# Another order for the stick-breaking loop, and a value projection that goes chunk by chunk

**Profile.** One profiled execution on the slowest core, in us unless ns is written; L12 is line 12 of the kernel. 1 busy time (PEld: TensorE's weight loads), 2 busy tenths in 40 slices (PEclk: granted clock), 3 DMA queues, 4 the chain that ended last, 5 costly groups with the idle time before them and its releaser, 6 DMA issues.

```text
span 1897.6 us, 22987 instructions
## 1 busy us (share of the span) xinstructions
PE 1866.9 (98%) x8794; PEld 1539.9 (81%) x8794; DVE 775.9 (41%) x719; ACT 642.0 (34%) x878; POOL 850.2 (45%) x396
## 2 busy tenths in 40 slices
PE   8999999999999999999999999999999999999998
PEld 6888888898888888888888888888766788888887
DVE  7442044524654421345323430435566454412343
ACT  5532232336443222223332221323456332222323
POOL 4443444563444434435534444444535344444532
PEclk9999999999999999999999999999999999999999
DMA  5322322352232233223323323323300123233222
GB/s 178 111 78 86 124 89 73 104 168 66 73 111 89 83 95 110 89 85 96 106 89 91 102 83 110 100 75 93 114 29 23 45 90 109 72 105 111 88 71 84
DMA packets 216925, 175.57 MB, mean 93 GB/s; under 512 B 3166, under 2 KB 215980, under 8 KB 216876
## 3 DMA queue, kind: packets, MB, share of 16 engines
q1 hardware_dynamic: 216876, 174.90, 29.7%
HBM read 172.79 MB, written 2.10 MB: 92 GB/s over the span
## 4 chain that ended last, share of the span: by engine, by line
PE 93%; DVE 3%; issue 1%; ACT 1%; POOL 1%; DMA 0%; SPq 0%; DVEq 0%; ACTq 0%
PE ps L484 30%; PE ps L486 29%; PE ps L485 29%; PE ps L670 1%; PE ps L665 1%; PE ps L752 1%; PE ps L634 0%; DVE ssq L1195 0%; DMA x_in<-in_x_dram 0%; PE ps L645 0%; PE ps L654 0%; PE ps L807 0%; DVE t_up L1195 0%; POOL w_lo L427 0%; ACT w_hi L907 0%
## 5 line engine op out<-in xcount | busy, mean ns | idle before, releaser
L427 POOL TENSOR_TENSOR w_lo<-raw,w_hi 128x1024 fp32r<-128x1024 f32 (+2 forms) x362 | 811.5, 2262 | 979.3 <-ACT w_hi L907 979.3
L907 ACT ACTIVATE w_hi<-raw 128x1024 fp32r<-128x1024 f32 (+2 forms) x362 | 329.6, 958 | 932.6 <-PE ps L486 926.3
L484 PE MATMUL ps<-u_hi,w_hi 128*128 128x512 f32 x1584 | 620.9, 392 | 3.8 <-DVE u_lo L1446 2.9
L486 PE MATMUL ps<-u_hi,w_lo 128*128 128x512 f32 x1584 | 617.0, 390 | 0.0
L485 PE MATMUL ps<-u_lo,w_hi 128*128 128x512 f32 x1584 | 617.0, 390 | 0.0
L484 PEld LDWEIGHTS ps<-u_hi,w_hi 128*128 128x128 f32 x1584 | 297.7, 188 | 68.4 <-issue 4.2
L486 PEld LDWEIGHTS ps<-u_hi,w_lo 128*128 128x128 f32 x1584 | 297.6, 188 | 62.2
L485 PEld LDWEIGHTS ps<-u_lo,w_hi 128*128 128x128 f32 x1584 | 297.7, 188 | 61.7 <-issue 1.0
L484 PE MATMUL ps<-mid_hi,w_hi 128*128 128x512 f32 x704 | 275.0, 391 | 0.9 <-DVE mid_lo L1195 0.9
L485 PE MATMUL ps<-mid_lo,w_hi 128*128 128x512 f32 x704 | 274.0, 389 | 0.0
L486 PE MATMUL ps<-mid_hi,w_lo 128*128 128x512 f32 x704 | 274.0, 389 | 0.0
(11 more groups left out here) (191 smaller groups left out, 1367.4 us busy)
## 6 DMA issues: line engine op xcount, KB each, us to landing
raw<-in_ffn_w_up_dram SPq DMA_DIRECT2D x44, 1024.0 KB, 5.3
raw<-in_ffn_w_gate_dram SPq DMA_DIRECT2D x43, 1024.0 KB, 5.3
raw<-in_ffn_w_down_dram SPq DMA_DIRECT2D x32, 768.0 KB, 4.6
raw<-in_ffn_w_down_dram SPq DMA_DIRECT2D x32, 640.0 KB, 4.3
raw<-in_a_w_in_dram SPq DMA_DIRECT2D x7, 1024.0 KB, 5.3
raw<-in_w_kv_dram SPq DMA_DIRECT2D x6, 1024.0 KB, 5.0
raw<-in_w_mem_kv_dram SPq DMA_DIRECT2D x4, 1024.0 KB, 5.1
raw<-in_a_w_out_dram SPq DMA_DIRECT2D x4, 1024.0 KB, 5.2
```

What stands on the lines that cost most here:

```text
L427: nc.gpsimd.tensor_tensor(w_lo[:, n % 2, part], raw[:, n % 2, part], w_hi[:, n % 2, part].bitcast(F32), ALU.subtract).then_inc(s_wlo, 1)
L484: nc.tensor.matmul(dst, s_hi, m_hi_, start=first, stop=False)
L486: return nc.tensor.matmul(dst, s_lo, m_hi_, start=False, stop=last)
L907: nc.scalar.activation(w_hi[:, n % 2, part], raw[:, n % 2, part], ACT.Copy).then_inc(s_whi, 1)
```

**Old kernel.**

| what | value |
|---|---|
| median of 3 runs | 1900.7 us (1899.99 to 1902.66) |
| the profiled execution: time, span | 1899.37 us, 1897.6 us |
| TensorE matmul busy | 1866.9 us, 98% of the span |
| VectorE, ScalarE, GpSimd busy | 775.9, 642.0, 850.2 us |
| mean granted TensorE clock | 0.997 |
| chain of work that ended last | TensorE 93%, VectorE 3%, issue 1%, ScalarE 1%, GpSimd 1% |

**Computes.**

```python
# shared K and V, from the stream after layer 0
kv = rms_norm(x, kv_norm) @ w_kv                  # (512, 1024) @ (1024, 1536)
...
# stick-breaking attention, 12 heads of 64, for a block of 128 queries
z = einsum('bqhd,bkhd->bhqk', qi, k) * scale
causal = key_pos[None, :] < qpos[:, None]
log_beta = log_sigmoid(z)
log_one_minus = where(causal, log_sigmoid(-z), 0.0)
suffix = cumsum(log_one_minus, axis=3, reverse=True) - log_one_minus
a = where(causal, exp(log_beta + suffix), 0.0)
y = einsum('bhqk,bkhd->bqhd', a, v)
...
x = x + 0.5 * (silu(h @ w_gate) * (h @ w_up)) @ w_down   # h = rms_norm(x, gain)
```

**Change tried.** It reorders the loop on all four engines. On TensorE an iteration now makes scores A of the next pair first, then the sums of A with the high halves ahead of the low ones, the sums of B, half of the values of the pair before, scores B of the next pair around the other half, B's sums into A, the sums of C and the next scores C. ScalarE finishes B before A; VectorE takes the absolute values of A and B of the next pair earlier and that of C last; the weight unit that was split inside the loop is split behind it. Apart from the loop, the last unit of the value projection runs over the feature chunks outermost, so that ScalarE may overwrite an input chunk when TensorE has done with it, and the sum of squares in the memory stage stands one projection later.

```diff
--- before.py
+++ after.py
@@ -248,7 +248,7 @@
 
         s_raw = [sem("s_raw0"), sem("s_raw1")]
         s_whi, s_wlo = sem("s_whi"), sem("s_wlo")
-        s_unit, s_evac = sem("s_unit"), sem("s_evac")
+        s_unit, s_evac, s_chunk = sem("s_unit"), sem("s_evac"), sem("s_chunk")
 
         s_uhi, s_ulo = sem("s_uhi"), sem("s_ulo")
         s_sq, s_acc = sem("s_sq"), sem("s_acc")
@@ -454,12 +454,10 @@
             sb_low(B_, 0)
             for c in range(PAIRS):
                 sb_low(C_, c)
-                if c == 2:
-                    lo_until(PLAN.b_out + 1, PLAN.b_out + 2)
                 if c + 1 < PAIRS:
                     sb_low(A_, c + 1)
                     sb_low(B_, c + 1)
-            lo_until(PLAN.b_out + 2, PLAN.total)
+            lo_until(PLAN.b_out + 1, PLAN.total)
 
         def nothing():
             pass
@@ -521,6 +519,24 @@
                 last.then_inc(s_unit, 1)
                 steps[3]()
 
+            def unit_by_chunk(n, o_hi, o_lo):
+
+                weights(n, 0)
+                wh, wl = whi_v(n, DK), wlo_v(n, DK)
+                for k in range(DK):
+                    if k == DK // 2:
+                        second_half(n, 0)
+                    for t in range(TT):
+                        dst = ps[:, bank(n) + t // 2, t % 2 * UC:(t % 2 + 1) * UC]
+                        toks = slice(t * P, (t + 1) * P)
+                        for term, (o, w) in enumerate(((o_hi, wh), (o_hi, wl), (o_lo, wh))):
+                            last = nc.tensor.matmul(dst, o[:, k, toks], w[:, k, :],
+                                                    start=k == 0 and t % 2 == 0 and term == 0,
+                                                    stop=k == DK - 1 and term == 2, skip_group_check=True)
+                    if k < DK - 1:
+                        last.then_inc(s_chunk, 1)
+                last.then_inc(s_unit, 1)
+
             def u_ready(event):
                 def ready(k):
                     if event == 0 and k + 3 < DK:
@@ -550,7 +566,7 @@
                         unit_T(gu, 0, u_hi, u_lo, ready=u_ready(event),
                                steps=(nothing, nothing, nothing, nothing if norm == 0 else sums))
                         unit_T(gu + 1, 0, u_hi, u_lo,
-                               steps=(sums, nothing, other_gains, nothing) if norm == 0 else NO_STEPS)
+                               steps=(nothing, sums, other_gains, nothing) if norm == 0 else NO_STEPS)
                         first = 2
                     with pe.Fori(0, (f - first) // 2) as j:
                         i = j * 2
@@ -616,9 +632,9 @@
             pe.wait_ge(s_m_lo, DK)
             for l in range(2):
                 unit_T(PLAN.mem + 2 * l, 0, m_hi, m_lo, width=NM)
+                unit_N(PLAN.mem + 2 * l + 1, m_hi, m_lo, tiles=MT)
                 if l == 0:
                     sum_squares(N_MIX[0], True)
-                unit_N(PLAN.mem + 2 * l + 1, m_hi, m_lo, tiles=MT)
 
 
             def mem_scores(l, h):
@@ -669,10 +685,18 @@
 
                 return nc.tensor.matmul(dst, w, m, start=False, stop=True, skip_group_check=True)
 
-            def both_low(dst, w, x, c, heads, cols):
-
-                sb_add(dst, w, sp_hi[x][c % 2][:, heads, cols])
+            def add_high(dst, w, x, c, heads, cols):
+
+                return sb_add(dst, w, sp_hi[x][c % 2][:, heads, cols])
+
+            def add_low(dst, w, x, c, heads, cols):
+
                 return sb_add(dst, w, sp_lo[x][c % 2][:, heads, cols])
+
+            def add_both(dst, w, x, c, heads, cols):
+
+                add_high(dst, w, x, c, heads, cols)
+                return add_low(dst, w, x, c, heads, cols)
 
             def sb_scores_a(c):
                 if c >= 2:
@@ -713,45 +737,54 @@
 
             def sb_sums_a(c):
                 z = ps_of(A_, c)
+                pe.wait_ge(s_sphi[A_], c + 1)
+                for e in range(2):
+                    add_high(z[:, e, :], tri_r[:], A_, c, e, WHOLE)
+                    add_high(z[:, e, 2 * P:3 * P], minus_r[:], A_, c, e, BLOCK3)
                 pe.wait_ge(s_splo[A_], c + 1)
                 for e in range(2):
-                    both_low(z[:, e, :], tri_r[:], A_, c, e, WHOLE)
-                    both_low(z[:, e, 2 * P:3 * P], minus_r[:], A_, c, e, BLOCK3)
+                    add_low(z[:, e, :], tri_r[:], A_, c, e, WHOLE)
+                    add_low(z[:, e, 2 * P:3 * P], minus_r[:], A_, c, e, BLOCK3)
+
+            def sb_sums_b(c):
                 pe.wait_ge(s_splo[B_], c + 1)
+                add_both(ps_b, tri_r[:], B_, c, WHOLE, WHOLE)
+                last = add_both(ps_b[:, :, P:], minus_r[:], A_, c, WHOLE, BLOCK3)
+                last.then_inc(s_tri[B_], 1)
+
+            def sb_sums_b_on_a(c):
+                z = ps_of(A_, c)
                 for e in range(2):
-                    last = both_low(z[:, e, P:3 * P], minus_r[:], B_, c, e, WHOLE)
+                    last = add_both(z[:, e, P:3 * P], minus_r[:], B_, c, e, WHOLE)
                 last.then_inc(s_tri[A_], 1)
-
-            def sb_sums_b(c):
-                both_low(ps_b, tri_r[:], B_, c, WHOLE, WHOLE)
-                last = both_low(ps_b[:, :, P:], minus_r[:], A_, c, WHOLE, BLOCK3)
-                last.then_inc(s_tri[B_], 1)
 
             def sb_sums_c(c):
 
                 pe.wait_ge(s_sp[C_], c + 1)
                 z = ps_of(C_, c)
                 for e in range(2):
-                    both_low(z[:, e, P:], minus_r[:], A_, c, e, BLOCK1)
-                    both_low(z[:, e, 2 * P:], minus_r[:], B_, c, e, WHOLE)
-                    both_low(z[:, e, 3 * P:], minus_r[:], A_, c, e, BLOCK3)
+                    add_both(z[:, e, P:], minus_r[:], A_, c, e, BLOCK1)
+                    add_both(z[:, e, 2 * P:], minus_r[:], B_, c, e, WHOLE)
+                    add_both(z[:, e, 3 * P:], minus_r[:], A_, c, e, BLOCK3)
                 pe.wait_ge(s_splo[C_], c + 1)
                 for e in range(2):
-                    last = both_low(z[:, e, :], tri_r[:], C_, c, e, WHOLE)
+                    last = add_both(z[:, e, :], tri_r[:], C_, c, e, WHOLE)
                 last.then_inc(s_tri[C_], 1)
 
-            def sb_values(c):
+            def sb_values(c, blocks):
                 for x in (A_, B_, C_):
                     pe.wait_ge(s_a[x], c + 1)
                 if c:
                     pe.wait_ge(s_bylo, c)
 
-                for j, (x, cols) in enumerate(((C_, WHOLE), (A_, BLOCK1), (B_, WHOLE), (A_, BLOCK3))):
+                for j in blocks:
+                    x, cols = ((C_, WHOLE), (A_, BLOCK1), (B_, WHOLE), (A_, BLOCK3))[j]
                     for e in range(2):
                         h = 2 * c + e
                         last = nc.tensor.matmul(ps_y[e * HD:(e + 1) * HD, j * P:], vB[:, j, h * HD:(h + 1) * HD],
                                                 aT[x][c % 2][:, e, cols], start=j == 0, stop=j == TT - 1)
-                last.then_inc(s_bv, 1)
+                if j == TT - 1:
+                    last.then_inc(s_bv, 1)
 
             def mem_steps(l):
 
@@ -837,8 +870,9 @@
             unit_T(n, 0, u_hi, u_lo, ready=u_ready(U_KV), steps=(nothing, nothing, nothing, lambda: sum_squares(N_KV, True)))
             unit_T(n + 1, 0, u_hi, u_lo)
             unit_T(n + 2, 0, u_hi, u_lo)
-            for c in range(3):
+            for c in range(2):
                 unit_N(n + 3 + c, u_hi, u_lo)
+            unit_by_chunk(n + 5, u_hi, u_lo)
             ffn(1, 0, PLAN.ffn[1][0])
 
             n = PLAN.b_in
@@ -849,27 +883,33 @@
 
             sb_scores_c(0)
             mem_values(1, MH - 1)
-            pe.wait_ge(s_pylo, 2 * MH)
-            for c in range(PAIRS - 1):
+            for c in range(PAIRS):
+                if 0 < c < PAIRS - 1:
+                    sb_scores_a(c + 1)
                 sb_sums_a(c)
-                sb_scores_a(c + 1)
                 sb_sums_b(c)
+                if c == 0:
+                    pe.wait_ge(s_pylo, 2 * MH)
+                    sb_scores_a(1)
                 if c:
-                    sb_values(c - 1)
-                sb_scores_b(c + 1, 0)
-                sb_scores_c(c + 1)
-                sb_scores_b(c + 1, 1)
-                sb_sums_c(c)
-            sb_sums_a(PAIRS - 1)
-            sb_sums_b(PAIRS - 1)
-            sb_values(PAIRS - 2)
+                    sb_values(c - 1, (0, 1))
+                if c + 1 < PAIRS:
+                    sb_scores_b(c + 1, 0)
+                if c:
+                    sb_values(c - 1, (2, 3))
+                if c + 1 < PAIRS:
+                    sb_scores_b(c + 1, 1)
+                sb_sums_b_on_a(c)
+                if c + 1 < PAIRS:
+                    sb_sums_c(c)
+                    sb_scores_c(c + 1)
 
             def y_ready_b(k):
                 if k < GK:
                     pe.wait_ge(s_bylo, k + 1)
 
             pe.wait_ge(s_a[C_], PAIRS - 1)
-            out_proj(PLAN.b_out, y_ready_b, (lambda: sb_sums_c(PAIRS - 1), lambda: sb_values(PAIRS - 1), nothing, nothing))
```

(36 more changed lines are left out.)

**Forecast.** The prediction took the kernel as bound by TensorE nearly everywhere, so only its waits could be won: 1900.7 - 6.5 + 1.5 - 2.9 - 0.5 = 1892.3 us, range 1887 to 1898 us.

**Outcome.** The kernel now needs 0.66% less time.

The changed kernel takes 1887.64 us (median of 4 runs, 1887.17 to 1888.33) against 1900.85 us (4 runs, 1899.99 to 1902.66) for the kernel before. The ratio is 0.9934, 95% interval 0.9922 to 0.9945: 0.66% faster, some 12.5 us. I had forecast 1892.3 us, range 1887 to 1898 us. The profiled execution has a span of 1886.1 us (before: 1897.6), TensorE is busy for 1865.7 us of it (before: 1866.9), and the mean granted clock is 0.999 (before: 0.997).

What follows compares the result with a forecast made beforehand.

Steps and rivals of the forecast that it cites:

- The forecast's terms for them: Gains forecast: 5.0 us for the reordered loop, 2.9 us at the value projection's end, 0.5 us net in the memory stage.
- I count the 6.5 us as gone: Stick-breaking loop: TensorE's waits for low halves, 3.5 us for block 2's logarithms (B) and 3.0 us for A, all go.
- The new wait in the first pair: Loop's first pair: TensorE reaches C's own sums before GpSimd's 2.37 us subtraction ends; estimated 1.5 us, once.
- The reason given for A's wait: Loop: both low-half waits arise because the B tile finishes late, its steps sitting behind others in each engine's order.
- adds B's sums into A at the end of the iteration: Loop: with earlier scores A and B before C, this gives each low half most of an iteration to arrive; 6.5 us.
- the 2.9 us of waits for the new input chunks: Value projection's end: chunk by chunk, seven of eight are free before the projection ends, so all 2.9 us go.
- 0.5 us net: Memory stage: moved sum hides about half of 2.4 us of waits, but roots and inverse come later before next weights.
- The clock was left out: Loop stretch with granted clock 0.89, 13.19 of 15 us busy: a fuller TensorE may avoid it; not counted.

**Why the prediction was right or wrong.**

The forecast was 1892.3 us, a gain of 8.4 us over 1900.7; measured were 1887.64 us, 0.66% less than before (ratio 0.9934), which lies 0.6 us inside the lower end of the range, 1887 us. The direction and the main mechanism were right: TensorE sets the end, no matmul was added, and what goes are its waits. The gain is made of three parts that add up. With the reordered loop alone the kernel took 1894.73 us (ratio 0.997), with the chunked value projection alone 1895.93 us (0.9979), with the two moved sums of squares alone 1896.91 us (0.998), all against 1900.14 us. The forecast's terms for them were 5.0, 2.9 and 0.5 us; 5.7, 4.0 and 3.8 us were measured by the ratios, so every term was too small.

**The main cause: in the loop TensorE no longer waits for the low halves.** Before, it waited 3.5 us for B's and 3.0 us for A's, and 1.6 us for two other things (the last memory output and B's exponential). After, it waits 2.8 us in the loop: 2.0 us in the first pair (0.35 for B's low half, 0.28 for C's sum, 1.35 for C's low half) and 0.74 us in the last, for B's low half. The pairs between went from 12.95 us with 1.03 us of wait in each (the period with the weight unit out of the way) to 12.04 to 12.06 us with none. The step "I count the 6.5 us as gone" was nearly right as a sum: 1.1 us of it stayed, 0.35 us in the first pair and 0.74 us in the last.

**The new wait in the first pair had the size that was forecast, but not by its working.** I estimated 1.5 us, because VectorE takes A's absolute value (1.22 us) ahead of C's sum; the trace shows 1.35 us at that place. The order is the cause, but not through the 1.22 us. VectorE idled to 1401.60, 1.93 us after C's logarithm was ready (1399.67), because TensorE had not yet made the scores A that stood first in VectorE's list. Without that idle time C's low half would have ended at about 1405.2 us, before TensorE came to it at 1405.84, and there would have been no wait, by an estimate from these rows. That the 1.5 us came out is luck.

**The reason given for A's wait was half wrong.** I put both waits down to the order of the tiles. But 1.81 of the 3.0 us stood behind a weight unit that held GpSimd for 5.16 us inside the loop. With this unit moved alone the kernel took 1898.95 us (ratio 0.9993, interval 0.9984 to 1.0002): A's wait fell by 1.8 us and B's rose by 1.0 us, since the pair that had been held by the weights now met the wait that every other pair had. A wait that is removed uncovers the next one of its pair. The rest of the waits went only with the new order of the tiles.

**The orders of ScalarE and VectorE alone bring nothing.** With ScalarE's and VectorE's new order and TensorE's old one the kernel took 1922.36 us, 1.2% more than before: TensorE waited 7.4 us for A's exponential and 8.1 us for A's low half. With B's sums into A put back early in the changed kernel, the wait for B's low half stayed at 1.1 us and the loop grew by only 1.4 us. So the forecast's "adds B's sums into A at the end of the iteration" was not what removed the wait for B; what is left of the reason is where the scores stand. The last pair of the changed kernel bears this out. It has no next scores A to make ahead of its sums, and TensorE begins those 10.54 us after the pair before, not 12.04; B's low half is there in step with the other pairs (12.0 us after the one before), and TensorE waits 0.74 us for it. TensorE's new order under the old ones of ScalarE and VectorE was not tried; nor were the high halves ahead of the low ones, or the split of the values, by themselves.

**The value projection was undersized.** The forecast took the 2.9 us of waits for the new input chunks. The stretch became 3.6 us shorter in the change and 3.5 us in the kernel with that part alone. All the waits are gone: the high half of the first chunk is written while TensorE still works on the projection. Rows of the timeline, first before, then after:

```profile
977.37 1.95 ACT L1116 ACTIVATE u_hi<-xT,gains 128x512 fp32r<-128x512 f32 x3 [9.45 <-PE ps L486]
...
979.02 0.47 PE L484 MATMUL ps<-u_hi,w_hi 128*128 128x512 f32 x1 [1.69 <-DVE u_lo L1446]
...
979.22 1.99 ACT L907 ACTIVATE w_hi<-raw 128x1024 fp32r<-128x1024 f32 x2
```

```profile
972.27 0.72 ACT L1159 ACTIVATE u_hi<-xT,gains 128x512 fp32r<-128x512 f32 x1 [0.72 <-PE ps L533]
...
974.95 0.40 PE L482 MATMUL ps<-u_hi,w_hi 128*128 128x512 f32 x1
```

Before, ScalarE begins at 977.37, when the projection has ended, and TensorE's next product comes after 1.69 us of idle time; the rounding of a weight unit (979.22) then stands before the fourth chunk. After, the copies begin at 965.61, follow TensorE at one in 1.44 us (the sixth is shown), and TensorE goes on at 974.95 without a wait. The 0.6 us beyond the listed waits are in part a matter of counting. A wait is counted from the modelled end of the matmul before, but matmuls in a stream overlap: from the start of the last one (977.05) to the next (979.02) it was 1.97 us in place of 0.12, so 1.85 us were lost where 1.69 are listed, and 1.38 where 1.23 are, at 986.24. That is 3.2 of the 3.5 us; the rest stays open. How much the weight unit gives that is now rounded behind the eighth copy was not measured apart.

**The memory stage was mis-sized most, and one edit was overlooked.** I gave the moved sum of squares 0.5 us net, expecting the roots to hold up the next weights. The trace shows no wait of that kind. After, the sum stands behind the projection (TensorE at 390.18), ScalarE has loaded its table while it waited (386.71), and its two roots take under 1 us:

```profile
386.71 1.28 ACT L960 ACT_TABLE_LOAD   x1
...
390.18 1.02 PE L552 MATMUL ps<-ssq,ones 128*128 128x512 f32 x2
...
392.02 0.26 ACT L960 ACTIVATE rms_col<-ps,eps 128x4 f32<-128x4 f32 x1 [4.03 <-PE ps L555]
...
392.19 0.68 ACT L956 ACTIVATE rms<-ps,eps 128x512 f32<-128x512 f32 x1
```

The stretch shrank by 1.6 us. A second edit was in the diff and not in my sum: the first block's sum of squares is one step later, too. Its wait of 1.15 us went, one of 0.21 us came. Counted from the product that follows TensorE's last wait for an input chunk (23.54 us before, 23.49 after), the copy of the memory keys came 363.1 us later before and 362.3 after: 0.8 us.

**The clock was left out, and it seems to count on average.** In the profile of before a stretch of the loop that holds the 1.81 us wait had a clock of 0.89. Of five kernels with the old memory stage three had a clock of 0.91 over 20 us there, after the 1.29 us wait, and the stretch took about 31.8 us in place of 30.4. The fall comes in some executions and not in others. In the changed kernel's profile the loop and the memory stage show 1.00 throughout, and its runs have a mean clock of 0.998 to 0.999, 28 runs of the kernel before 0.995 to 0.998. Of eleven runs with only the weight unit moved, five at 0.999 took 1897.3 us on average and five at 0.997 took 1900.5 us. The Trainium skill, TensorE: Matmul & The Clock Gate, section "HAM oscillation — how this bites in real kernels", describes a kernel in which waits for a transfer send TensorE back to half clock, and counts as their cost half of the time spent there. By that rule 4 us in the memory stage at a clock of 0.58 and 0.57 cost an estimated 1.7 us, (0.42 + 0.43) x 2; the measured 1.4 us is near it. The waits that the page describes are longer than the 1.29 us here, and that this wait caused the fall is not proved: with it the fall came in three of five profiles, without it in none of three. How much of the 12.5 us is clock can't be told from single profiles; the parts without it, by the stretches (0.8, 1.6, 3.6, and 4.4 from 85.6 us in a profile of the old loop in which the clock did not fall to 81.2), sum to 10.4 us, which leaves about 2 us for the clock and for the scatter between executions.

**Given back:** TensorE's waits in the loop fell from 8.1 to 2.8 us, by 5.3, and its stretch at full clock by 4.4 us. Its busy time there for the same matmuls rose by 1.0 us, from 76.99 in the old loop at full clock to 77.98. Which of them became longer is not settled, since the ends of matmuls are modelled.

**What to carry to other kernels.**

In a loop over several engines, find the tile whose chain is finished last and make its first step earlier on the engine that starts the chain; then reorder the other engines to fit. The same reordering on the followers alone made this kernel 1.2% slower. Where a buffer is read by the last product of a stage and rewritten for the next stage, put the chunk loop outermost in that product, so that the rewriting hides behind it. When a long wait has an obvious culprit, check what the other iterations wait for, because that is what removing it will uncover; and read the granted clock behind the longest waits. An iteration that lacks the work which hides a wait, as the first and the last do, needs a look of its own.

**What the runs showed of the hardware.**

VectorE's rounding copy of B to its high half takes 0.43 us when GpSimd is idle, as here in the kernel before:

```profile
1415.76 0.43 DVE L1483 CAST sp_hi_b<-sp_l_b 128x512 fp32r<-128x512 f32 x1
```

In the changed loop it takes 1.49 us in the median and up to 2.09 us. It ends shortly after GpSimd's running subtraction ends. Two places of the changed kernel:

```profile
1407.77 2.35 POOL L449 TENSOR_TENSOR sp_lo_a<-sp_l_a,sp_hi_a 128x1024 fp32r<-128x1024 f32 x1 [0.63 <-DVE sp_hi_a L1526]
...
1408.32 2.09 DVE L1526 CAST sp_hi_b<-sp_l_b 128x512 fp32r<-128x512 f32 x1
...
1420.09 2.36 POOL L449 TENSOR_TENSOR sp_lo_a<-sp_l_a,sp_hi_a 128x1024 fp32r<-128x1024 f32 x1 [1.94 <-DVE sp_hi_a L1526]
...
1420.53 0.68 DVE L1517 SCALAR_TENSOR_TENSOR sp_l_b<-ps,sp_l_b 128x512 f32<-128x512 f32 x1
1421.24 1.49 DVE L1526 CAST sp_hi_b<-sp_l_b 128x512 fp32r<-128x512 f32 x1
```

The subtraction of the first place ends at 1410.12 and the copy at 1410.41; at the second place it is 1422.45 and 1422.73, both 0.3 us behind. Where the copy begins first, it is the subtraction that is longer: in the kernel before one of GpSimd's weights took 2.84 us in place of 2.36, begun at 1437.76 while VectorE's copy of A ran to 1438.35. An operation of VectorE that reads PSUM keeps its length beside GpSimd (0.68 us at 1420.53). The Trainium skill, GPSIMD Engine Reference, section "1. Specifications", says that GpSimd shares its SBUF interfaces with VectorE and that some forms of VectorE's instructions contend for them; the trace agrees for this copy. It costs little here, since GpSimd can't begin the low half of B before its own work is done: GpSimd idled 0.37 and 0.36 us at the two places. In the last pair, where TensorE does wait for that low half, up to 0.36 of the 0.74 us are this.

The weight unit in the old loop held GpSimd for 5.16 us, yet only 0.8 us of net wait in the loop hung on it (1.81 less the 1.03 that came in its place). And a wait of only 1.29 us was followed, in three of five profiles, by a stretch at reduced clock, in one of them 4 us at 0.58 and 0.57.
